# Rotating the past keys on GpSimd instead of VectorE

## The edit

GpSimd runs `rotate_k` for the four tiles, in its list between the last low half and the `hrstd` instructions. VectorE's copy of it is gone. The tile 0 call also waits for `m_read` = CT, since `kr_tmp` moves: it now lies over `bb`, `bbc` and `whi_c` (the tables of the S5 input and the buffer of a weight chunk's high part), no longer over `rot`. Because `whi_c` is what ScalarE's first `split_out` writes, that call waits for `rope_done` in place of `m_read`.

```diff
+        kr_tmp, = overlay([("kr_tmp", [P, 4, HEADS, HD], F32)])
...
-        _, kr_tmp = overlay([("rot_at", [P, 8704], F32), ("kr_tmp", [P, 4, HEADS, HD], F32)])
...
@@ gpsimd
             for t in range(DT):
                 lo_half(t, 1)
+            def rotate_k(t):
+
+                pool.wait_ge(kt_ready, t + 1)
+                if t == 0:
+                    pool.wait_ge(m_read, CT)
+                    pool.wait_ge(own_turned, 2)
+                k = kt[:, t].rearrange("p (h w d) -> p h w d", h=HEADS, w=2)
+                cos, sin = (cstv(n)[:, HEADS * HD * t:HEADS * HD * (t + 1)].rearrange("p (h d) -> p h d", h=HEADS)
+                            for n in ("rk_cos", "rk_sin"))
+                st.mark(tt(kr_tmp[:, 0], k[:, :, 0], cos, ALU.mult))
+                st.mark(tt(kr_tmp[:, 1], k[:, :, 1], sin, ALU.mult))
+                st.mark(tt(kr_tmp[:, 2], k[:, :, 0], sin, ALU.mult))
+                st.step(tt(kr_tmp[:, 3], k[:, :, 1], cos, ALU.mult))
+                st.mark(tt(k[:, :, 0], kr_tmp[:, 0], kr_tmp[:, 1], ALU.subtract))
+                st.step(tt(k[:, :, 1], kr_tmp[:, 2], kr_tmp[:, 3], ALU.add))
+            for t in range(4):
+                rotate_k(t)
+            pool.sem_inc(rope_done, 1)
...
@@ scalar, split_out
-                act.wait_ge(*((m_read, CT), (half_done, 3), (tok_ready, 4), (nf_ready, 1))[i])
+                act.wait_ge(*((rope_done, 1), (half_done, 3), (tok_ready, 4), (nf_ready, 1))[i])
...
@@ vector
-            def rotate_k(t):
...
             rotary(k_o, swp_k, 1).then_inc(qd_ready, 1)
-            for t in range(4):
-                rotate_k(t)
-            dve.sem_inc(rope_done, 1)
             rotary(q_o, swp, 2).then_inc(qd_ready, 1)
```

## The program it belongs to

```python
x1, x2 = x[..., :half], x[..., half:]
return jnp.concatenate([x1 * cos - x2 * sin, x1 * sin + x2 * cos], axis=-1)
```

## Baseline

| what | value |
|---|---|
| median of three runs | 688.14 us (687.96 to 688.33) |
| the profiled execution's own time | 688.24 us |
| its span on the slowest core (core 5) | 686.5 us |
| spans of the eight cores | 676.9 to 686.5 us |
| PE busy | 640.0 us, 93% of the span |
| DVE busy | 543.2 us, 79% |
| ACT busy | 256.7 us, 37% |
| POOL busy | 193.5 us, 28% |

### One profiled run, no edit

One profiled execution on the slowest core, in us unless ns is written; L12 is line 12 of the kernel. 1 busy time (PEld: TensorE's weight loads), 2 busy tenths in 40 slices (PEclk: granted clock), 3 DMA queues, 4 the chain that ended last, 5 costly groups with the idle time before them and its releaser, 6 DMA issues.

```text
span 686.5 us, 8174 instructions; the slowest of 8 cores (676.9 to 686.5 us)
## 1 busy us (share of the span) xinstructions
PE 640.0 (93%) x3068; PEld 483.6 (70%) x3068; DVE 543.2 (79%) x804; ACT 256.7 (37%) x316; POOL 193.5 (28%) x278
## 2 busy tenths in 40 slices
PE   4799999999999899999999899999996995999994
PEld 0127888888887688888888689877874973666563
DVE  0348989999689899999996676557799678998874
ACT  1346234322211113221332345681301615877662
POOL 0000003999999999940000000340000000000000
PEclk9899999999999999999999999999999997999997
DMA  9995696879476665564754222322544349999970
GB/s 264 330 336 163 193 243 175 214 232 292 154 196 189 208 250 235 205 238 150 280 206 147 63 76 94 122 107 78 215 163 146 126 130 317 313 346 330 345 271 20
DMA packets 20631, 140.04 MB, mean 204 GB/s; under 512 B 2544, under 2 KB 2800, under 8 KB 5488
## 3 DMA queue, kind: packets, MB, share of 16 engines
q1 hardware_dynamic: 20592, 139.52, 62.2%
HBM read 138.61 MB, written 0.90 MB: 203 GB/s over the span
## 4 chain that ended last, share of the span: by engine, by line
PE 70%; DVE 13%; DMA 11%; issue 3%; ACT 2%; SPq 1%; DVEq 0%; ACTq 0%
PE acc L1372 26%; PE acc L1377 13%; PE acc L1728 5%; PE acc L1530 5%; DVE pn L784 4%; DMA late<-in_ada_pe 4%; DMA raw<-in_down 3%; DMA late_eighth<-in_down 3%; PE acc L1731 3%; PE acc L1410 2%; PE pn L1728 2%; PE pn L1530 2%; PE acc L1475 2%; DVE wlo L981 1%; DMA raw<-in_up 1%
## 5 line engine op out<-in xcount | busy, mean ns | idle before, releaser
L784 DVE SCALAR_TENSOR_TENSOR pn<-ada,c_row 128x1024 f32<-128x1024 f32 x144 | 184.0, 1278 | 3.2
L1372 PE MATMUL acc<-hl,whi 128*128 128x512 f32 x672 | 164.3, 396 | 0.0
L1372 PEld LDWEIGHTS acc<-hl,whi 128*128 128x128 f32 x672 | 126.6, 188 | 30.9
L507 ACT ACTIVATE whi<-raw 128x2048 fp32r<-128x2048 f32 (+2 forms) x48 | 81.1, 1693 | 60.9 <-DMA raw<-in_down 42.4
L981 DVE TENSOR_TENSOR wlo<-raw,whi 128x2048 fp32r<-128x2048 f32 (+2 forms) x41 | 83.9, 2047 | 12.9 <-ACT whi L507 10.5
L1377 PE MATMUL acc<-hl,wlo 128*128 128x512 f32 x336 | 85.5, 396 | 0.0
L1372 PE MATMUL acc<-hid,whi 128*128 128x512 f32 x308 | 74.6, 397 | 2.9 <-ACT whi L507 2.9
L1377 PEld LDWEIGHTS acc<-hl,wlo 128*128 128x128 f32 x336 | 63.3, 188 | 15.4
L507 ACT ACTIVATE hid<-h 128x512 fp32r<-128x512 f32 x22 | 13.9, 633 | 154.0 <-DVE h L1005 154.0
L1372 PEld LDWEIGHTS acc<-hid,whi 128*128 128x128 f32 x308 | 57.9, 189 | 17.7 <-ACT whi L507 3.7
L488 POOL TENSOR_TENSOR hl<-h,hl 128x256 fp32r<-128x256 f32 (+1 forms) x16 | 12.6, 789 | 142.1 <-ACT hl L507 141.9
(11 more groups left out here) (363 smaller groups left out, 1073.7 us busy)
## 6 DMA issues: line engine op xcount, KB each, us to landing
ada<-in_ada SPq DMA_DIRECT2D x36, 1024.0 KB, 6.1
raw<-in_up SPq DMA_DIRECT2D x30, 1024.0 KB, 9.0
raw<-in_down SPq DMA_DIRECT2D x16, 704.0 KB, 6.8
raw<-in_proj SPq DMA_DIRECT2D x8, 1024.0 KB, 4.9
late<-in_up SPq DMA_DIRECT2D x8, 1024.0 KB, 21.1
ada_pe<-in_ada_pe SPq DMA_DIRECT2D x4, 1024.0 KB, 11.7
late<-in_ada_pe SPq DMA_DIRECT2D x4, 1024.0 KB, 27.9
more<-in_up SPq DMA_DIRECT2D x4, 1024.0 KB, 17.0
```

What stands on the lines that cost most here:

```text
L507: return fn(out, in_, ACT.Copy, scale=scale)
L784: ins = stt(out=junk, in0=ada[i % 2][:, k], scalar=1.0, in1=c_row[:, c], op0=ALU.mult, op1=ALU.mult, accum_out=mod[:, ADA_DVE[2 * i + k], ...
L1372: mm(bank(n), w_of(whi[c % HI], t), rhs[:, t, part], start=(t == 0 and part == 0), stop=False)
```

## On the chip

New time over old: 0.9954, so close to no change.

| | before | after |
|---|---|---|
| median (7 runs each, side by side) | 688.14 us | 685.07 us |
| ratio after/before, 95% interval | | 0.9954 [0.9933, 0.9976] |
| the profiled execution | 688.24 us | 686.57 us |
| its span on the slowest core | 686.5 us (core 5) | 684.6 us (core 7) |
| DVE busy | 543.2 us | 541.2 us |

The account below looks back on a forecast made before the run. VectorE's rotation of the k tiles was taken to hold up TensorE's past state: 688.24 less 1.3 (earlier start) less 2.0 (clock kept) gives 684.9, stated as 685.0 us; range 682.4 to 688.6.

Parts of the forecast that it names:

- 1.3 + 2.0: Forecast gains in us at TensorE's past state: 1.3 from its earlier start, 2.0 from running at full clock.
- Alternation: GpSimd and VectorE take turns when VectorE has two SBUF inputs: 17 turns at some 0.42 us; likeliest case, chance 0.45.
- Scans: VectorE's two scans were taken to hold the port like products, each delayed 0.4 to 0.5 us by a GpSimd turn.
- The rival that scans don't hold the port: Some eight GpSimd operations pass free beside VectorE's scans; total 682.4 us; chance 0.13, shared with cheaper turns.
- GpSimd's own end: GpSimd's 24 rotation operations were to end at about 523.7 us, among VectorE's twelve rotations.
- The slower rival: GpSimd gets no turn among VectorE's adds and rotations, some 14 operations wait until about 526.5; total 693.8 us; chance 0.09.
- TensorE's waits: Around the v projection: its start 1.0 us later than with the old 0.59 wait, and a 1.9 us stand mid-way.
- The past state: TensorE's step after the turn of the own keys: to start at 530.0 us, against 531.29 before.
- The no gain rival: A turn costs VectorE 0.6 us instead of 0.42; past state starts at 533.1, total 688.0 us; chance 0.13.
- The clock: TensorE's clock stays at 1.00 before the past state, which then takes 3.8 us for 5.79: 2.0 us gained.
- the rival "the clock falls": TensorE's clock falls before the past state despite shorter pauses, only 1.3 us gained, total 686.9 us; chance 0.20.
- What is late next: Later work (y, Gelu, last output chunk loads issued 5 us later, `split_out`) stays hidden; otherwise up to 5 us come back.

Follow-up runs that it names:

- e1: Changed kernel with GpSimd's 24 operations replaced by writes that read nothing, the k tiles left unrotated; 678.06 us, ratio 0.9892 to the kernel before.
- e2: Kernel before plus GpSimd's 24 operations on scratch only, VectorE still rotating the k tiles after GpSimd is done; 693.41 us, ratio 1.011.
- a1: The changed kernel run again with no further edit; 731.37 us against 733.51 for the kernel before, no ratio.
- e5: Changed kernel, but VectorE rotates tile 0 in its early wait, GpSimd only tile 1, VectorE tiles 2 and 3 behind its own k; 708.16 us, ratio 0.9924.
- e3: Kernel before plus 36 useless TensorE products in front of the past state; 685.95 us, ratio 1.0007.
- e7: Kernel before plus 24 useless TensorE products in front of the past state; 732.22 us against 733.51 for the kernel before, no ratio.
- e4: Changed kernel, but GpSimd rotates only tiles 0 and 1, VectorE tiles 2 and 3 behind its own k; 709.88 us, ratio 0.9952 to the kernel before.
- group 1: Runs on one chip: e1, e2 and e3 beside the kernel before, which took 685.96 us.
- group 2: Runs on another chip: e4, e5, e6 and a repeat of the changed kernel beside the kernel before, which took 713.41 us.
- group 4: Runs on another chip: e10 beside the kernel before, which took 723.14 us.
- e10: Repeat of e6 on another chip; 716.32 us, ratio 0.992 to the kernel before.
- e6: Changed kernel, but VectorE rotates tile 0 in its early wait, GpSimd tiles 1 and 2, VectorE tile 3 behind its own k; 708.17 us, ratio 0.9914.
- e8: e5 plus five useless TensorE products in the last wait before the past state; 728.69 us against 733.51 for the kernel before, no ratio.

## Looking back

### Why the prediction was right

The forecast was 685.0 us and the median came out at 685.07, by the terms that were worked out. That the two agree to 0.07 is luck: the seven runs of after reach from 682.33 to 686.57, and the interval of the ratio is 3 us wide. What bears the forecast out is the stage, where 1.3 + 2.0 was forecast and 1.38 + 2.05 measured.

- *Alternation.* It is shown, by e1 against after (GpSimd reads or only writes) and by e2. The own k was to be ready 7.2 late, at 529.4; it is at 530.78 - 1.46 = 529.32, 7.07 late, and e2 has the same 7.07 by itself. A turn among the rotations was put at 0.53 where they follow directly; 1.35 for 0.82 is 0.53. Seventeen instructions are lengthened, as forecast, eight of them among the rotations where some nine were forecast. The rows before held products and a subtract beside GpSimd, but no add, for all that the prediction says; after shows the adds, up to 1.03 for 0.48.
- *Scans.* The term was taken from products, since no row had a scan. After shows GpSimd behind each of them. The two were to cost 0.4 to 0.5 each, and cost 0.75 together, a little less. The rival that scans don't hold the port falls. By the Trainium skill (SBUF — State Buffer, Who interferes with whom) contention needs a GpSimd instruction that reads; one that only writes goes free. The runs agree, for the subtracts and adds and for the scan too: 6.41 for 5.66 beside reads, 5.66 beside e1's writes.
- *GpSimd's own end.* Predicted at 523.7, measured at 525.11 - 1.46 = 523.65. The slower rival, that GpSimd gets no turn among VectorE's adds and rotations, falls: it ends at 523.65, among the rotations, where that rival had it wait until 526.5.
- *TensorE's waits.* The start of the v projection was to wait 1.0 more than the 0.59 of before, and its middle 1.9; they wait 1.64 and 1.61. The second is 0.3 under, and hidden: the own k came later than the copy of v anyway.
- *The past state* was to start at 530.0, and starts at 531.37 - 1.46 = 529.91. The no gain rival had 533.1.
- *The clock* was to stay at 1.00, with pauses of 1.2 and less, and give 2.0; the pauses were 1.30 and 1.02, and it gave 2.05 on the slowest core. This step was right as a likelihood, not as a rule: the rival "the clock falls" happened on core 5 of the very same profile, with the same waits to 0.01:

```profile
524.98 0.80 PE L1621 MATMUL pn<-z,lc 128*32 128x80 f32 x32 [1.29 <-DVEq L1193]
526.80 0.61 PE L1628 MATMUL acc<-prm,k_o 128*80 128x128 f32 x4 [1.03 <-DVE k_o L1203]
527.25 5.36 PE L1634 MATMUL acc<-vt,kt 128*128 128x128 f32 x32
```

That core was not the slowest (682.0 us). Over the three profiles of the changed kernel the clock held in 19 of 24 cores. Where the slowest core loses it, as in a1, 1.6 of the 3.4 us go; that it held on the slowest core of the first profile was the likelier case, and partly luck.

- *What is late next* was hidden, as forecast. The last three output chunks are issued at 529.95 - 1.46 = 528.49 (predicted 528.5), ScalarE waits for them three times, the longest 1.14 us, and no wait of TensorE or VectorE follows from it. The weight load was to come at 553 and came at 554.38 - 1.46 = 552.92; from it to the end nothing is given back on balance.

By the Trainium skill (Perfetto Trace Analysis, Optimizing Scalar/DVE Operations) moving work from VectorE to GpSimd may not help, as they share a read port. Here it is nearly so: of 9.06 us that left VectorE 1.4 came out at the past state's start, and the rest of the gain is TensorE's clock.

Open is what decides whether the clock falls after the same waits. And a split that also keeps the turns away from the instructions ahead of the v projection, which by e1 has up to 2.9 us left, wasn't tried. And e5 with its filler, whose stage was the shortest of the splits on the cores at full clock, has no ratio to the kernel before.

### What to carry to other kernels

Work moved to GpSimd beside VectorE costs turns, not just time of its own: count the VectorE instructions with two SBUF inputs in the stretch, take one turn for each GpSimd instruction that meets one (0.42 us on average here, 7.07 over 17), and set the sum against what leaves. Place such work first where the other engine waits or reads PSUM, and leave the rest where it was: two tiles on GpSimd, with one in VectorE's own wait and one left behind, gained more than four. And where a hole in front of TensorE is made smaller, look at the granted clock behind it on every core; there it can be worth more than the hole, but waits of 0.9 to 1.6 us gave either outcome. Products of no use in the hole kept the clock in e3, at the price of a later start, and in e7, at none on the cores whose v projection ran at full clock.

### What the runs showed of the hardware that was not expected

- The clock fell after short waits. In e4, waits of 0.84 and 1.52 to 1.56 with 0.63 us of products between them were enough in four cores of eight; in e5, 0.84 and 1.21 to 1.25 in five. In the changed kernel waits of at most 1.30 and 1.03 were enough in 5 of 24. The lengths of the waits don't say in which core it falls.
- A float32 product of 128 columns is two TensorE instructions of about 0.11 us each (72 in 8.20 us, 48 in 5.52).
- A pair of scans beside GpSimd costs 0.75 us, while each of the two GpSimd instructions takes 3.25 instead of 0.73: the engine that waits out a scan pays the more.
- Chips differ more than these kernels do: the kernel before had a median of 685.96 us on the chip of group 1, 713.41 on that of group 2 and 723.14 on that of group 4. The mean granted clock of a core, 0.98 in e1, was 0.90 to 0.93 in e4 and 0.88 to 0.90 in e10. The stage looked at here still came out at the same lengths in e6 and in e10, 37.23 and 3.74, but not in e7 and e8, where the granted clock was 0.81 in the v projection of the slowest core.
